# Last norm of a two-layer decoder kernel: turn the scaled feature tiles first, apply the inverse root at eviction, store in four transfers

## The chip, the cores and the metric

The kernel runs on 1 core of one Trainium2 chip. The metric is the device time of one execution in microseconds (us). The kernel before takes 2636.07 us, the median of 3 runs (2634.15 to 2638.22).

## What is computed

Two decoder layers on x of shape (1, 512, 1024), each with a SwiGLU half step, a token mixer (retention and sliding-window attention) and a second SwiGLU half step, and behind both layers a last RMS norm. Only that norm and the half step ahead of it matter here:

```python
def rmsnorm(x, gain):
    xf = x.astype(jnp.float32)
    y = xf * lax.rsqrt(jnp.mean(xf * xf, axis=-1, keepdims=True) + NORM_EPS)
    return (y * gain.astype(jnp.float32)).astype(x.dtype)
...
        x = x + 0.5 * g3[:, None, :] * swiglu(h, ffn2_w_up[l], ffn2_w_down[l])
    return rmsnorm(x, final_norm)
```

## The kernel before

**Layout.** The residual stream lives in SBUF feature by token: `XV` (sb_x_or_values) has 8 tiles of 128 features (KT = 8) by 512 tokens, fp32. The output is wanted token by feature, so the end of the kernel has to transpose: TT = 4 groups of 128 tokens, 1024 features each.

**The stage ahead of the change.** A SwiGLU half step is done in two halves. The second half of the second half step (`ffn(l, 1)`, half = 1) ends with a loop `down(j, ...)` over KT/2 = 4 pairs of output tiles, two units (s = 0, 1) a pair. A unit of the PE is 11 reduction tiles of three matmuls (lines 1433 to 1435) into bank `pA[s]` (ps_proj). DVE adds the unit's result, times the gate, into tile k = 2j + s of XV (`add_gated`, L1006). ACT squares that tile (`square`, L533), and POOL adds the squares of tiles 1 to 6 up as they come (`add_squares`, L446). In layer 0, ACT also makes the next layer's input from the tile (`scaled_hi`, L551) inside an `If`; in the last layer that `If` is skipped. Weights of the next unit are rounded by ACT (L522), and DVE makes the remainder (L853), far ahead of their use.

**The last norm before.** After the layer loop, each engine's program has a tail:

- PE: `sum_squares(6)` (L1399) is 4 matmuls against a column of ones over POOL's sum, then, once ACT has squared tile 7, 4 more over that square; each of these fp32 matmuls stands in the trace as 2 rows. The sums per token lie in `pS[:, 0:4]`.
- DVE: `rstd_of` (L894 to L902), 12 small dependent instructions, makes the inverse root for the 128 x 4 tokens, into `rstd` (sb_small).
- PE: `spread_rstd` (L1487) turns these columns into a row of 512 tokens that is the same on all partitions, in `pO` (ps_o).
- Then per tile k: DVE multiplies tile k by that row and by the norm weight (L1370) into `tbuf`, PE transposes 4 blocks of it (L1712) into `pA[k % 2]`, ACT copies the bank into `out_tok` (L825). The DVE waits for the transposes two tiles back, PE for the copy two tiles back.
- SP: two transfers (L427) of 512 features for all tokens, the first after 4 copies, the second after all 8.

```python
            for k in range(KT):
                if k >= 2:
                    dve.wait_ge(y_out, k - 1)
                g = vcols[:, GAIN_COL["final"] + k:GAIN_COL["final"] + k + 1]
                dve.scalar_tensor_tensor(tbuf[k % 2], pO[:, :], g, XV[:, k, :], ALU.mult, ALU.mult).then_inc(t_ready, 1)
```

Of the kernel before, what the change touches and what calls it, by code (L numbers as in the profile page):

```python
# [19 lines left out]
D, T, DEPTH, P = 1024, 512, 2, 128  # L20
FF = 2816
KT = D // P
TT = T // P
# [83 lines left out]
def decoder(nc, x, c, positions, norm_ffn1, norm_mix, norm_ffn2, final_norm, w_ada, b_ada,  # L107
# [5 lines left out]
    with ctx:  # L113
# [77 lines left out]
        pO = ctx.enter_context(nc.psum_tensor("ps_o", [P, T], F))  # L191
        pS = ctx.enter_context(nc.psum_tensor("ps_small", [P, T], F))
        pC, pU = pM[:, 3, :], pM[:, 2, 0:4]

# [32 lines left out]
        mg_ready, mg_hi, mg_lo = sem("mg_ready"), sem("mg_hi"), sem("mg_lo")  # L227
        y_out, o_tok, stored = sem("y_out"), sem("o_tok"), sem("stored")

# [78 lines left out]
        def in_next_layer(eng, l, f, work):  # L308

            if f == 0:  # L310
                work()
            else:
                with eng.If(l < DEPTH - 1):
                    work()

        def next_layer(l):
# [21 lines left out]
        def _(sp):  # L338
# [46 lines left out]
            with sp.Fori(0, DEPTH) as l:  # L385
# [37 lines left out]
                ffn_loads(l, 1, 1)  # L423
            for h in range(2):

                sp.wait_ge(o_tok, 4 * (h + 1))
                sp.dma_start(out[0].rearrange("(t p) d -> p t d", p=P)[:, :, 512 * h:512 * (h + 1)],  # L427
                             out_tok[:, :, 512 * h:512 * (h + 1)]).then_inc(stored, 16)
            sp.wait_ge(stored, 32)

# [82 lines left out]
        def _(act):  # L513
# [27 lines left out]
            def load_next_layers_job(l, n):  # L541
                with act.If(l < DEPTH - 1):
                    next_l = nc.s_assert_within(l + 1, 1, DEPTH - 1, skip_runtime_bounds_check_because="the last layer does not come here")
                    for s in range(2):
                        act.wait_ge(ada_used, 2 * job_no(l, JOBS + n) + s + 1)
                        act.dma_start(ada_raw[s], ada_v[next_l, n, s]).then_inc(ada_in[s], 16)

            def scaled_hi(no, k):

                act.wait_ge(gain_ready, no + 1)  # L550
                act.activation(Hhi[:, k, :], XV[:, k, :], ACT.Copy, scale=gain[:, bass.ds(k, 1)]).then_inc(gx_hi, 1)  # L551
# [51 lines left out]
            def ffn(l, f):  # L603
                name, first = FFN[f]
                for half in range(2):
# [27 lines left out]
                    def down(j, n_next, load=None):  # L633
                        end = half == 1 and isinstance(j, int) and j > 0
                        for s in range(2):
# [4 lines left out]
                            if half == 1:  # L640
                                square(3 * l + (3 if f else 1), 2 * j + s, s, bank_free[s], g0 + HALF + j + 2)
                                in_next_layer(act, l, f, lambda: scaled_hi(3 * l + (3 if f else 1), 2 * j + s))
                            if load and s == 0:
                                load(l, j)
# [53 lines left out]
            with act.Fori(0, DEPTH) as l:  # L698
# [123 lines left out]
                ffn(l, 1)  # L822
            for k in range(KT):
                act.wait_ge(y_out, k + 1)
                act.activation(out_tok[:, :, P * k:P * (k + 1)], pA[k % 2][:, :].rearrange("p (t c) -> p t c", c=P),  # L825
                               ACT.Copy).then_inc(o_tok, 1)


        @block.vector
        def _(dve):  # L830
# [533 lines left out]
            rstd_of(TT, 1.0 / D, ss_ready, 3 * DEPTH + 1)  # L1364
            dve.wait_ge(rb_ready, 4 * DEPTH + 1)
            for k in range(KT):
                if k >= 2:
                    dve.wait_ge(y_out, k - 1)
                g = vcols[:, GAIN_COL["final"] + k:GAIN_COL["final"] + k + 1]
                dve.scalar_tensor_tensor(tbuf[k % 2], pO[:, :], g, XV[:, k, :], ALU.mult, ALU.mult).then_inc(t_ready, 1)  # L1370


        @block.tensor
        def _(pe):
# [191 lines left out]
            with pe.Fori(0, DEPTH) as l:  # L1566
# [135 lines left out]
                with pe.Fori(0, KT // 2) as j:  # L1702
                    out(j)
                ffn(l, 1)
            sum_squares(3 * DEPTH)
            spread_rstd(4 * DEPTH, pO, 0).then_inc(rb_ready, 1)
            for k in range(KT):
                pe.wait_ge(t_ready, LAYER_SPLITS * DEPTH + k + 1)
                if k >= 2:
                    pe.wait_ge(o_tok, k - 1)  # L1710
                for t in range(TT):
                    last = pe.transpose(pA[k % 2][:, P * t:P * (t + 1)], tbuf[k % 2][:, P * t:P * (t + 1)], ident)  # L1712
                last.then_inc(y_out, 1)

# [19 lines left out]
```

## Time and profile before

| | us |
|---|---|
| median of 3 runs | 2636.07 (2634.15 to 2638.22) |
| the profiled execution, its own time | 2641.1 |
| its span, from the first to the last instruction | 2639.3 |
| busy in the span: PE, DVE, ACT, POOL | 2528.4, 1538.1, 868.8, 200.0 |

The span is the part of the profiled execution that the trace shows; 1.8 us of its time lie around it. All times in the rows below are microseconds from the span's start, so the tail that is changed lies at its right end, from 2617.5 to 2639.3. A duration of a matmul row is modelled and overlaps the next one's; the distance between starts tells the pace. PEclk is the granted clock of TensorE as a share of 2.4 GHz (0.50 is 1.2 GHz).

### The profile page before, as it was taken

To read this page: it belongs to the slowest core of one execution; us is meant where nothing else is said; L and a number is where in the kernel's file an instruction comes from. 1 tells how busy PE (TensorE), PEld (TensorE's weight loads), DVE (VectorE), ACT (ScalarE), POOL (GpSimd) and SP (SyncE) were. 2 spreads that over 40 slices of the span, in tenths; PEclk is the share of its full clock that TensorE was granted. 3 is DMA by queue.
4 is the path that set the end of the run, shared out by engine and by line. 5 is a ranking of instruction groups with operands and counts; after the bars stand their busy time and mean duration, and the time that the engine had idled before them with its cause. 6 is when DMAs were issued, how large, how long until landed. Compare 5 with 4: busy or idle time off the path is not lost.

```text
span 2639.3 us, 36089 instructions
## 1 busy us (share of the span) xinstructions
PE 2528.4 (96%) x11645; PEld 2064.5 (78%) x11645; DVE 1538.1 (58%) x2345; ACT 868.8 (33%) x1320; POOL 200.0 (8%) x163
## 2 busy tenths in 40 slices
PE   5999999999999999999999999998999999999998
PEld 4788887767778878888878888776777888788886
DVE  6876777566743457633477677856665445533333
ACT  2331332444432233222332222335443223331222
POOL 5100002000000040000030000200000001200001
PEclk7999999999999999999999999999999999999999
DMA  6465663311123425533336656432111343233331
GB/s 221 130 198 160 191 198 105 112 56 56 56 60 100 127 80 159 166 89 95 111 93 199 187 167 200 142 112 65 56 56 49 95 128 95 80 101 90 96 110 65
DMA packets 494953, 307.21 MB, mean 116 GB/s; under 512 B 8904, under 2 KB 488472, under 8 KB 494232
## 3 DMA queue, kind: packets, MB, share of 16 engines
q1 hardware_dynamic: 427288, 239.10, 30.7%
q10 hardware_dynamic: 67584, 67.12, 8.0%
q8 instruction: 40, 0.66, 0.1%
q14 instruction: 41, 0.34, 0.0%
HBM read 299.89 MB, written 6.29 MB: 116 GB/s over the span
## 4 chain that ended last, share of the span: by engine, by line
PE 73%; DVE 14%; ACT 5%; issue 5%; POOL 1%; DVEq 0%; DMA 0%; ACTq 0%; SPq 0%; POOLq 0%
PE ps_proj L1433 23%; PE ps_proj L1435 23%; PE ps_proj L1434 23%; ACT sb_scratch L667 2%; DVE sb_w_lo L853 2%; DVE sb_small L1122 1%; DVE sb_scratch L1119 1%; DVE sb_scratch L927 1%; DVE sb_scratch L1142 1%; ACT sb_w_hi L522 1%; DVE sb_scratch L865 1%; PE ps_mid L1637 1%; PE ps_mid L1589 1%; PE ps_mid L1591 1%; PE ps_mid L1590 1%
## 5 line engine op out<-in xcount | busy, mean ns | idle before, releaser
L1433 PE MATMUL ps_proj<-sb_a_hi,sb_w_hi 128*128 128x512 f32 x1888 | 736.9, 390 | 0.6 <-DVE sb_w_lo L853 0.5
L1435 PE MATMUL ps_proj<-sb_a_hi,sb_w_lo 128*128 128x512 f32 x1888 | 736.0, 390 | 0.0
L1434 PE MATMUL ps_proj<-sb_a_lo,sb_w_hi 128*128 128x512 f32 x1888 | 735.6, 390 | 0.0
L853 DVE TENSOR_TENSOR sb_w_lo<-sb_raw,sb_w_hi 128x1024 fp32r<-128x1024 f32 (+1 forms) x388 | 502.5, 1295 | 335.5 <-ACT sb_w_hi L522 324.5
L522 ACT ACTIVATE sb_w_hi<-sb_raw 128x1024 fp32r<-128x1024 f32 (+1 forms) x388 | 431.1, 1111 | 775.1 <-PE ps_proj L1435 735.9
L1433 PE MATMUL ps_proj<-sb_h_hi,sb_w_hi 128*128 128x512 f32 x1280 | 515.2, 402 | 13.3 <-DVE sb_w_lo L853 6.3
L1434 PE MATMUL ps_proj<-sb_h_lo,sb_w_hi 128*128 128x512 f32 x1280 | 505.3, 395 | 0.0
L1435 PE MATMUL ps_proj<-sb_h_hi,sb_w_lo 128*128 128x512 f32 x1280 | 505.3, 395 | 0.0
L1433 PEld LDWEIGHTS ps_proj<-sb_a_hi,sb_w_hi 128*128 128x128 f32 x1888 | 355.1, 188 | 74.9 <-issue 1.8
L1435 PEld LDWEIGHTS ps_proj<-sb_a_hi,sb_w_lo 128*128 128x128 f32 x1888 | 355.2, 188 | 74.5
L1434 PEld LDWEIGHTS ps_proj<-sb_a_lo,sb_w_hi 128*128 128x128 f32 x1888 | 355.0, 188 | 73.3
L1433 PEld LDWEIGHTS ps_proj<-sb_h_hi,sb_w_hi 128*128 128x128 f32 x1280 | 244.8, 191 | 77.8 <-issue 19.8
L1435 PEld LDWEIGHTS ps_proj<-sb_h_hi,sb_w_lo 128*128 128x128 f32 x1280 | 244.3, 191 | 52.6
L1434 PEld LDWEIGHTS ps_proj<-sb_h_lo,sb_w_hi 128*128 128x128 f32 x1280 | 245.1, 191 | 50.3
L865 DVE SCALAR_TENSOR_TENSOR sb_scratch<-sb_scratch,sb_c_act 128x256 f32<-128x256 f32 x448 | 227.8, 509 | 16.0
L446 POOL TENSOR_TENSOR sb_scratch<-sb_scratch 128x512 f32<-128x512 f32 x42 | 68.9, 1641 | 1871.5 <-ACT sb_scratch L533 1870.6
L1006 DVE SCALAR_TENSOR_TENSOR sb_x_or_values<-ps_proj,sb_half_gate,sb_x_or_values 128x512 f32 (+1 forms) x80 | 60.0, 750 | 204.3 <-PE ps_proj L1435 202.6
L1029 DVE TENSOR_TENSOR sb_scratch<-sb_scratch,ps_proj 128x512 f32<-128x512 f32 x80 | 55.0, 688 | 177.6 <-PE ps_proj L1435 177.4
L614 ACT ACTIVATE sb_scratch<-ps_proj 128x512 f32<-128x512 f32 x80 | 48.0, 600 | 309.8 <-PE ps_proj L1435 309.8
L920 DVE SCALAR_TENSOR_TENSOR sb_h_lo<-sb_x_or_values,sb_gain,sb_h_hi 128x512 fp32r<-128x512 f32 (+1 forms) x48 | 69.0, 1445 | 8.8 <-ACT sb_h_hi L551 8.6
L667 ACT ACTIVATE sb_scratch<-sb_scratch,sb_small 128x256 f32<-128x256 f32 x128 | 63.2, 495 | 0.0
L1589 PE MATMUL ps_mid<-sb_w_hi,sb_h_hi 128*128 128x512 f32 x128 | 53.0, 414 | 9.9 <-ACT sb_x_or_values L735 7.6
(160 smaller groups left out, 1829.9 us busy)
## 6 DMA issues: line engine op xcount, KB each, us to landing
sb_raw<-in_ffn_w_up SPq DMA_DIRECT2D x176, 512.0 KB, 3.8
sb_scratch<-in_w_ada ACTq DMA_DIRECT2D x128, 512.0 KB, 4.3
sb_raw<-in_w_in SPq DMA_DIRECT2D x100, 512.0 KB, 3.8
sb_raw<-in_ffn_w_down SPq DMA_DIRECT2D x64, 704.0 KB, 4.5
sb_raw<-in_w_branch_swa SPq DMA_DIRECT2D x16, 512.0 KB, 3.6
sb_raw<-in_w_branch_ret SPq DMA_DIRECT2D x16, 512.0 KB, 3.6
sb_raw<-in_w_out SPq DMA_DIRECT2D x16, 512.0 KB, 3.5
sb_scratch<-in_w_ada SPq DMA_DIRECT2D x14, 512.0 KB, 8.2
```

Source lines behind the costliest of these rows:

```text
L446: pool.tensor_tensor(square_sum, square_sum, squares[:, k % 2, :], ALU.add).then_inc(sq_used, 1)
L522: act.activation(Whi[s][:, 0:n], raw[s][:, 0:n], ACT.Copy).then_inc(hi_ready, 1)
L667: last = act.activation(p, p, ACT.Exp, bias=neg_m[w][:, n:n + 1], scale=HD ** -0.5, accum_out=row_sum[w][:, n:n + 1])
L853: dve.tensor_tensor(Wlo[s][:, 0:n], raw[s][:, 0:n], Whi[s][:, 0:n].bitcast(F), ALU.subtract).then_inc(lo_ready, 1)
L865: ins = dve.scalar_tensor_tensor(ada_acc, ada_raw[s][:, k % 4, :], col, ada_acc, ALU.mult, ALU.add)
L920: dve.scalar_tensor_tensor(Hlo[:, k, :], XV[:, k, :], gain[:, bass.ds(k, 1)], Hhi[:, k, :].bitcast(F), ALU.mult, ALU.subtract).then_inc(gx ...
L1006: dve.scalar_tensor_tensor(XV[:, m, :], pA[s][:, :], half_gate[:, bass.ds(m, 1)], XV[:, m, :], ALU.mult, ALU.add).then_inc(bank_free[s], 1)
L1029: dve.tensor_tensor(work, side, pA[1][:, :], ALU.mult).then_inc(bank_free[1], 1)
L1433: pe.matmul(bank, Whi[s][:, w], hi, start=first, stop=False)
L1434: pe.matmul(bank, Whi[s][:, w], lo, start=False, stop=False)
L1435: return pe.matmul(bank, Wlo[s][:, w], hi, start=False, stop=last)
L1589: pe.matmul(pM[:, t, :], Hhi[:, k, tok], Whi[s][:, w], start=(k == 0), stop=False)
```

## The change

- ACT multiplies each finished feature tile by the norm weight, in place, right behind its square, in the loop of the last layer (`final_scale`, inside a new `If`).
- PE transposes tiles 0 to 3 for all four token groups into the four banks of ps_mid ahead of the sums of squares, and tiles 4 to 7 behind them, into four other banks (`last_banks`: ps_proj0, ps_proj1, ps_o, ps_small). The last of these holds the sums, so PE waits for the inverse root before it writes there. `spread_rstd` and the pass of DVE over the tiles ahead of the transposes are gone.
- A row of the banks is now a token, and the inverse root a number per partition: DVE evicts the first 512 features of each token group times `rstd`, ACT the last 512.
- SP stores each token group, 128 rows of 1024 features, as soon as both halves are there: four transfers in the place of two.

```diff
+        last_banks = [pA[0], pA[1], pO, pS]
...
+        def in_last_layer(eng, l, work):
+
+            with eng.If(l > DEPTH - 2):
+                work()
...
-            for h in range(2):
-
-                sp.wait_ge(o_tok, 4 * (h + 1))
-                sp.dma_start(out[0].rearrange("(t p) d -> p t d", p=P)[:, :, 512 * h:512 * (h + 1)],
-                             out_tok[:, :, 512 * h:512 * (h + 1)]).then_inc(stored, 16)
-            sp.wait_ge(stored, 32)
+            for n in range(TT):
+
+                sp.wait_ge(o_first, n + 1)
+                sp.wait_ge(o_last, n + 1)
+                sp.dma_start(out[0].rearrange("(t p) d -> p t d", p=P)[:, n, :], out_tok[:, n, :]).then_inc(stored, 16)
+            sp.wait_ge(stored, 16 * TT)
...
+            def final_scale(k):
+
+                act.activation(XV[:, k, :], XV[:, k, :], ACT.Copy, scale=vcols[:, bass.ds(GAIN_COL["final"] + k, 1)]).then_inc(z_ready, 1)
+
...
                                 square(3 * l + (3 if f else 1), 2 * j + s, s, bank_free[s], g0 + HALF + j + 2)
                                 in_next_layer(act, l, f, lambda: scaled_hi(3 * l + (3 if f else 1), 2 * j + s))
+                                if f:
+                                    in_last_layer(act, l, lambda: final_scale(2 * j + s))
...
-            for k in range(KT):
-                act.wait_ge(y_out, k + 1)
-                act.activation(out_tok[:, :, P * k:P * (k + 1)], pA[k % 2][:, :].rearrange("p (t c) -> p t c", c=P),
-                               ACT.Copy).then_inc(o_tok, 1)
+            act.wait_ge(rstd_ready, 4 * DEPTH + 1)
+            for n in range(TT):
+                act.wait_ge(y_last, n + 1)
+                act.activation(out_tok[:, n, T:2 * T], last_banks[n][:, :], ACT.Copy, scale=rstd[:, n:n + 1]).then_inc(o_last, 1)
...
-            dve.wait_ge(rb_ready, 4 * DEPTH + 1)
-            for k in range(KT):
-                if k >= 2:
-                    dve.wait_ge(y_out, k - 1)
-                g = vcols[:, GAIN_COL["final"] + k:GAIN_COL["final"] + k + 1]
-                dve.scalar_tensor_tensor(tbuf[k % 2], pO[:, :], g, XV[:, k, :], ALU.mult, ALU.mult).then_inc(t_ready, 1)
+            dve.wait_ge(rstd_ready, 4 * DEPTH + 1)
+            for n in range(TT):
+                dve.wait_ge(y_first, n + 1)
+                dve.tensor_scalar(out_tok[:, n, 0:T], pM[:, n, :], rstd[:, n:n + 1], None, ALU.mult).then_inc(o_first, 1)
...
+            def turn(bank, n, k, first):
+
+                return pe.transpose(bank[:, P * (k - first):P * (k - first + 1)], XV[:, k, P * n:P * (n + 1)], ident)
+
+            half = KT // 2
+            for k in range(half):
+                pe.wait_ge(z_ready, k + 1)
+                for n in range(TT):
+                    last = turn(pM[:, n, :], n, k, 0)
+                    if k == half - 1:
+                        last.then_inc(y_first, 1)
             sum_squares(3 * DEPTH)
-            spread_rstd(4 * DEPTH, pO, 0).then_inc(rb_ready, 1)
-            for k in range(KT):
-                pe.wait_ge(t_ready, LAYER_SPLITS * DEPTH + k + 1)
-                if k >= 2:
-                    pe.wait_ge(o_tok, k - 1)
-                for t in range(TT):
-                    last = pe.transpose(pA[k % 2][:, P * t:P * (t + 1)], tbuf[k % 2][:, P * t:P * (t + 1)], ident)
-                last.then_inc(y_out, 1)
+            for s in range(2):
+                pe.wait_ge(bank_free[s], LAYER_GATED * DEPTH + 1)
+            for n in range(TT):
+                if n == TT - 1:
+
+                    pe.wait_ge(rstd_ready, 4 * DEPTH + 1)
+                for k in range(half, KT):
+                    pe.wait_ge(z_ready, k + 1)
+                    last = turn(last_banks[n], n, k, half)
+                last.then_inc(y_last, 1)
```

How the change moves instructions shows on PE, at the end of its program, behind the last unit. A row is an instruction with the semaphores it waits for; the 128x1 rows (L1399, then L1409) are the sums, ps_o the spread root, the others transposes. Before, the transposes of ps_proj all stand behind the sums:

```order
L1399 MATMUL ps_small<-sb_consts,sb_scratch 128x1 [waits sq_ready]
L1399 MATMUL ps_small<-sb_consts,sb_scratch 128x1 x3
L1487 MATMUL ps_o<-sb_consts,sb_small 128x128 [waits rstd_ready]
L1487 MATMUL ps_o<-sb_consts,sb_small 128x128 x3
L1712 MATMUL ps_proj<-sb_consts,sb_scratch 128x128 [waits t_ready]
```

Now, in the same place, from the first transpose behind the last unit:

```order
L1717 MATMUL ps_mid<-sb_consts,sb_x_or_values 128x128 [waits z_ready]
L1717 MATMUL ps_mid<-sb_consts,sb_x_or_values 128x128 x3
L1409 MATMUL ps_small<-sb_consts,sb_scratch 128x1 [waits sq_used]
L1409 MATMUL ps_small<-sb_consts,sb_scratch 128x1 x3
L1409 MATMUL ps_small<-sb_consts,sb_scratch 128x1 [waits sq_ready]
L1409 MATMUL ps_small<-sb_consts,sb_scratch 128x1 x3
L1717 MATMUL ps_proj<-sb_consts,sb_x_or_values 128x128 [waits z_ready,bank_free1,bank_free0]
L1717 MATMUL ps_proj<-sb_consts,sb_x_or_values 128x128 [waits z_ready] x7
L1717 MATMUL ps_o<-sb_consts,sb_x_or_values 128x128 [waits z_ready] x4
L1717 MATMUL ps_small<-sb_consts,sb_x_or_values 128x128 [waits z_ready,rstd_ready]
L1717 MATMUL ps_small<-sb_consts,sb_x_or_values 128x128 [waits z_ready] x3
```

The first two of these rows stand four times over, 16 transposes ahead of the sums; 12 more have moved between the sums and the root, and 4 are left behind the root.

The second place is ACT, in the code of the last pair of tiles (L539 is the square, was L533; L561 was L551). Now:

```order
L539 ACTIVATE sb_scratch<-sb_x_or_values 128x512 [waits sq_used]
L314 COMPARE_AND_BRANCH
L560 REGISTER_ALU
L561 ACTIVATE sb_h_hi<-sb_x_or_values,sb_gain 128x512 [waits gain_ready]
L314 UNCONDITIONAL_BRANCH
L319 COMPARE_AND_BRANCH
L556 ACTIVATE sb_x_or_values<-sb_x_or_values,sb_vector_cols 128x512
L319 UNCONDITIONAL_BRANCH
```

The last three of these rows are new: a second branch, the scaling of the tile, and the way back.

## Rows read from the trace of the kernel before

**Rows 1.** The page: span, busy time (us, share, instructions), and the chain by engine.

```profile
span 2639.3 us, 36089 instructions
PE 2528.4 (96%) x11645; PEld 2064.5 (78%) x11645; DVE 1538.1 (58%) x2345; ACT 868.8 (33%) x1320; POOL 200.0 (8%) x163
...
PE 73%; DVE 14%; ACT 5%; issue 5%; POOL 1%; DVEq 0%; DMA 0%; ACTq 0%; SPq 0%; POOLq 0%
```

**Rows 2.** Timeline of the tail: start, duration, engine, line, operation, count [idle before <-releaser].

```profile
2617.52 0.39 PE L1435 MATMUL ps_proj<-sb_a_hi,sb_w_lo 128*128 128x512 f32 x1
2617.75 0.95 PE L1399 MATMUL ps_small<-sb_consts,sb_scratch 128*128 128x1 f32 x8
2618.82 0.63 ACT L533 ACTIVATE sb_scratch<-sb_x_or_values 128x512 f32<-128x512 f32 x1 [6.84 <-DVE sb_x_or_values L1006]
2619.50 1.05 PE L1399 MATMUL ps_small<-sb_consts,sb_scratch 128*128 128x1 f32 x8 [0.81 <-ACT sb_scratch L533]
2620.59 0.16 DVE L894 TENSOR_SCALAR sb_small<-ps_small 128x4 f32<-128x4 f32 x1 [1.89 <-PE ps_small L1399]
...
2622.99 2.08 PE L1487 MATMUL ps_o<-sb_consts,sb_small 128*128 128x128 f32 x8 [2.43 <-DVE sb_small L902]
2625.10 1.41 DVE L1370 SCALAR_TENSOR_TENSOR sb_scratch<-ps_o,sb_vector_cols,sb_x_or_values 128x512 f32<-128x512 f32 x2 [2.17 <-PE ps_o L1487]
...
2632.02 0.66 PE L1712 MATMUL ps_proj<-sb_consts,sb_scratch 128*128 128x128 f32 x4
2632.02 1.29 ACT L825 ACTIVATE sb_scratch<-ps_proj 128x512 f32<-128x512 f32 x2 [0.21 <-PE ps_proj L1712]
2633.34 0.39 SPq L427 DMA_DIRECT2D out<-sb_scratch  x1
```

**Rows 3.** The lines of the transposes and of the stores, each alone: ns min/median/max, first and last start.

```profile
L1712 PE MATMUL ps_proj<-sb_consts,sb_scratch x32: 272/329/476, 2625.9 to 2632.4; 128*128 128x128 f32 x32
L427 SPq DMA_DIRECT2D out<-sb_scratch x2: 388/388/389, 2630.3 to 2633.3; - x2
DMA to landing us min/median/max: 4.8/5.2/5.6
```

**Rows 4.** Windows of the tail: length, busy (rows) of PE, PEld, DVE, ACT, POOL, PEclk, DMA share, GB/s.

```profile
2623.00:2625.00 2.00, 2.00 (x8) 1.76 (x8) 0.00 (x0) 0.00 (x0) 0.00 (x0) 0.50 0.00 0
2628.00:2629.00 1.00, 1.00 (x6) 0.86 (x7) 0.66 (x1) 0.51 (x1) 0.00 (x0) 0.50 0.00 0
2631.20:2631.60 0.40, 0.27 (x2) 0.28 (x3) 0.40 (x2) 0.39 (x1) 0.00 (x0) 1.00 0.84 317
2634.00:2634.40 0.40, 0.00 (x0) 0.00 (x0) 0.00 (x0) 0.00 (x0) 0.00 (x0) 1.00 0.42 138
2635.00:2636.00 1.00, 0.00 (x0) 0.00 (x0) 0.00 (x0) 0.00 (x0) 0.00 (x0) 1.00 1.00 367
2637.40:2637.80 0.40, 0.00 (x0) 0.00 (x0) 0.00 (x0) 0.00 (x0) 0.00 (x0) 0.50 0.07 26
```

**Rows 5.** DMA from 2630 to 2639.3: packets and bytes by queue.

```profile
q1 hardware_dynamic: 1056, 2.10, 60.9%
q8 instruction: 1, 0.02, 0.6%
```

**Rows 6.** Evictions of 128x512 out of PSUM, all of the kernel, by line and shape.

```profile
L1147 DVE COPY sb_scratch<-ps_mid 128x512 f32<-128x512 f32 x32 | 21.9, 684 | 2.0 <-PE ps_mid L1551 2.0
L825 ACT ACTIVATE sb_scratch<-ps_proj 128x512 f32<-128x512 f32 x8 | 4.8, 598 | 9.1 <-PE ps_proj L1712 8.8
```

**Rows 7.** Timeline of ACT in the same loop of layer 0, where the first `If` is taken.

```profile
1305.13 1.39 ACT L522 ACTIVATE sb_w_hi<-sb_raw 128x1408 fp32r<-128x1408 f32 x1 [4.96 <-PE ps_proj L1435]
1306.42 0.61 ACT L533 ACTIVATE sb_scratch<-sb_x_or_values 128x512 f32 x1
1306.94 0.71 ACT L551 ACTIVATE sb_h_hi<-sb_x_or_values,sb_gain  x1
```

**Rows 8.** DMA issues of the kernel: count, KB each, median us from issue to landing.

```profile
sb_raw<-in_ffn_w_up SPq DMA_DIRECT2D x176, 512.0 KB, 3.8
sb_raw<-in_w_out SPq DMA_DIRECT2D x16, 512.0 KB, 3.5
```

**Rows 9.** Window of the transposes of x at the start, with the load of x under way.

```profile
16.00:18.00 2.00, 0.50 (x3) 0.10 (x1) 1.95 (x2) 0.00 (x0) 1.91 (x2) 1.00 1.09 348
```

More of the change, by code:

```diff
@@ L227, in decoder @@
         mg_ready, mg_hi, mg_lo = sem("mg_ready"), sem("mg_hi"), sem("mg_lo")
-        y_out, o_tok, stored = sem("y_out"), sem("o_tok"), sem("stored")
+        z_ready, y_first, y_last, o_first, o_last, stored = (sem(n) for n in ("z_ready", "y_first", "y_last", "o_first", "o_last", "stored"))
         carrier = {"pool": sem("pool_carrier"), "dve": sem("dve_carrier")}
```

## Prediction, made before the changed kernel was timed

> **What bounds the kernel now.** I read the page first, then the chain of waits, then the timeline of the tail. The page [rows 1] shows PE busy 96% of a span of 2639.3 us and 73% of the chain on it: the body is a stream of matmuls in which DVE, ACT and POOL hide. The change leaves that stream alone except for one ACT instruction a unit, so its worth must be read from the tail, where PE no longer streams. The last product of the last unit starts at 2617.52 [rows 2], so the tail is some 21.5 us, 0.8% of the kernel, and no edit there can win more than a part of that.
>
> In the timeline [rows 2] the tail is one chain. ACT squares the last tile from 2618.82; the second half of the sums runs 2619.50 to 2620.55; the inverse root's twelve small DVE steps start at 2620.59 and end when PE can start the spread, at 2622.99; the spread takes 2.08; then eight tiles go through DVE, PE and ACT from 2625.10, and the last copy ends at 2633.31 (2632.02 + 1.29). The last store is issued at 2633.34 and lands 5.6 later [rows 3], at 2638.94; the span closes 0.36 behind that. During the spread and the first tiles TensorE is granted 0.50 [rows 4], 1.2 GHz, after PE stood still for 2.43 us [rows 2], so that this stretch is slow twice.
>
> **The sum.** All times are on this trace's clock.
>
> *Ahead of the sums.* Sixteen transposes now stand between the last product and the sums. Four of them took 0.66 at full clock [rows 2], one's modelled duration being 0.27 [rows 3], so their pace is (0.66 - 0.27) / 3 = 0.13 and sixteen take 2.1. PE came here at full clock and has no pause. The eight first rows of the sums, which before started at 2617.75 and took 0.95 [rows 2], now start at 2619.85 and end at 2620.8. By then the square of tile 7 is there (before, the second half started on it at 2619.50), so the second half starts at 2620.8: 1.3 us later than before. Before, PE stood still for 0.81 here and that is the only cover the sixteen have. Bounds: the pace of the sums' rows, 0.12 (16 x 0.12 = 1.9), and the median modelled duration 0.33 of a transpose [rows 3] (5.3). I take 0.13, the nearest row: same operation, full clock, no waits inside the four. It is a loss either way.
>
> *The root.* Twelve steps as before. They start at 2620.59 and whoever waits for them goes on at 2622.99; with 1.3 added, that is 2624.3.
>
> *Removed.* The spread (2.08), the first DVE pass, and the eight-tile pipeline. From the root to the end of the last copy were 2633.31 - 2622.99 = 10.3 us; what follows stands in their place.
>
> *The scaling on ACT.* One ACTIVATE a tile, 0.71 by the twin that scales a tile in layer 0 [rows 7]. There the square starts at 1306.42 and the scaling 0.52 later, with a taken branch between them. ACT idles 6.84 ahead of the last square [rows 2] and 4.96 ahead of a weight split [rows 7], so eight of these cost nothing; without that cover they would cost PE 0.7 a unit. For tile 7 it runs 2619.34 to 2620.05, and PE first needs that tile behind the sums, at about 2621.9 + 3 x 0.13. The second branch I bound by nothing and by one more 0.5; both stay under the 2 us of slack.
>
> *Twelve transposes behind the sums* run 2621.9 to 2623.5, under the root's steps: free. With 1.6 us of work there PE is still for only 0.8, so I do not expect the clock to fall; if it fell, the last four would take some 0.9 in place of 0.66, and they are needed only by ACT's fourth eviction, three evictions (1.8) behind the root. Free too.
>
> *Eviction.* Four by DVE, four by ACT, side by side. An eviction of this size costs DVE 0.684 and ACT 0.598 [rows 6]; a per-partition scale on ACT may make it 0.71 [rows 7], a two-operand DVE eviction has a pace of 0.70 [rows 2] (two in 1.41). I take 0.69. The first token group is complete at 2624.3 + 0.7 = 2625.0, the fourth at 2624.3 + 4 x 0.69 = 2627.1.
>
> *Stores.* Before, the first transfer was issued at 2630.3 [rows 3] and its data moved from 2631.26 (share 0.84 in the window from 2631.20 [rows 4]), 0.93 behind. So data move from 2625.9 now. All is 2.10 MB [rows 5], at 367 GB/s in a full window [rows 4]: 5.7 us, ended at 2631.6. The fourth transfer is issued at 2627.1, long before the first three have drained, so the engines never starve; before, there was a dip between the two (138 GB/s from 2634.0 [rows 4]). The rate for rows of 4 KB in place of 2 KB is not shown for stores; the load of x, which has such rows, moved at 348 [rows 9] (6.0 us), and I take 367, for the same direction. What follows the data: the first transfer's end at 2631.26 + 1.05 / 0.367 = 2634.1 and landed at 2635.1, 1.0 behind; the second's ended at 2637.1 and landed at 2638.94, 1.8 behind, with a single engine still at work (share 0.07 of 16, 26 GB/s [rows 4]) after an instruction fetch crossed the stores [rows 5]. I take the middle, 1.4, and keep 1.0 and 1.8 as ends.
>
> *Sum.* 2631.6 + 1.4 + 0.36 = 2633.4 for the span, against 2639.3: 5.9 us less. The profiled execution took 2641.1, 5.0 more than the median of the runs, and 1.8 of that lie outside the span; I take the difference over to the median: 2636.07 - 5.9 = 2630.2. Read the other way round: 10.3 us from root to last copy become 2.8, a gain of 7.5, of which the late sums take back 1.3; evictions end 6.2 us sooner. From there to the last landing were 5.6 us and are now 5.9, since all 2.1 MB, and no longer half of them, are still to be moved when the first group is ready. What ends last is then the drain of the stores.
>
> **Rivals.**
>
> 1. *The turns ahead of the sums cost more than their pace.* At 0.33 each they take 5.3, the second half of the sums starts at 2624.0 and all behind it is 4.5 late in place of 1.3: saving 5.9 - 3.2 = 2.7, time 2633.4. For it: no stretch of sixteen transposes stands in the tail, and the operand is now the residual tile. Against: the four of [rows 2] are the same instruction. Chance 0.13, with times from 2631.5 up.
>
> 2. *The stores are slower than taken*: 348 GB/s and a fetch crossing them again, 0.3 + 0.4 more, with evictions at 0.75: saving 5.0, time 2631.0. The trace has both numbers. Chance 0.18.
>
> 3. *Slower: four transfers on one queue pay their fixed part one after the other.* Place: SP's queue from 2625.0. A load of 512 KB lands 3.5 to 3.8 after its issue [rows 8]; a store of 1024 KB after 4.8 to 5.6 [rows 3], less 1.4 for the half of the data: 3.4 to 4.2. Four in a row from 2625.0 make 2638.6 to 2641.8, plus 0.36: from 0.3 less to 2.9 more than before, 2635.7 to 2639.0, at the middle 2637.3. It decides from 3.5 us each. Against it: the second transfer's data were moving from about 2634.3, before the first landed at 2635.1. Chance 0.04.
> The Trainium skill speaks for this one: DMA: Bandwidth & Descriptors, Rules for kernel authors, asks for at least 1 MiB per DMA for full bandwidth, and its section Anatomy of one DMA gives a fit (for transfers issued from GpSimd) of 2.0 us plus the bytes over 436 GB/s; taken one after the other, an estimate from that page is 4 x 3.2 = 12.8 us for these four and 2 x 4.4 = 8.8 for the two. By that serial reading the changed span would end near 2638.2. The two stores of this trace took 8.6 us from first issue to last landing, but overlapped, which the serial reading does not allow; so I keep the rule as rival 3 and not in the sum.
>
> 4. *The scaling on ACT reaches the stream.* If the second branch made ACT late by more than its 5 us of idle time a unit, PE would wait on weights in the last loop. The first branch costs nothing visible [rows 7]. Chance 0.02, a loss of some microseconds.
>
> **How the numbers follow.** The sum's case has 0.63, own range 2628.5 to 2631.8 (the low ends of turns, landing and rate together save 7.0; the medians of two kernels may each be off by a microsecond, as the runs before lie 4 us apart). Rivals 1 and 2 reach to 2633.4. The range 2627.8 to 2633.4 leaves out the slow rivals and the tails. About 0.2% (5.3 us) is what a measurement of this kernel tells from no change, so faster means under 2630.8. The sum's case gives faster in five of six, rival 2 in two of five, rival 1 hardly: 0.61. Slower by over 0.2% needs rivals 3 or 4 at their ends: 0.03. The rest, 0.36, is the same.
>
> **What would show it.** Right: the sums' second half at about 2620.8, DVE's first root step at 2621.9, DVE's first eviction at 2624.3, four stores issued 0.7 apart from 2625.0, data without a dip at 360 to 370 GB/s, TensorE at 1.00 through the last transposes, the span's end at 2633 to 2634; ACT's weight splits in the last loop still behind an idle time of about 5. Wrong: sums starting after 2621.5 (rival 1), a store whose data wait for the landing of the one before (rival 3), PE idle behind L865 in the last loop (rival 4), a span that ends less than 4 us sooner.

## The result, and the profile after

The first set of 8 runs each has the changed kernel at 2626.71 us (2625.19 to 2628.05) and the kernel before at 2637.09 us (2634.15 to 2641.01): ratio 0.9961, 95% interval 0.995 to 0.9972. Two more sets of the same kernel, made with the experiments below, gave 0.9967 (0.9956 to 0.9979) and 0.9975 (0.9966 to 0.9984). So the change wins, by 0.25% to 0.39%, 6.6 to 10.3 us. The forecast was 5.9 us, range 2627.8 to 2633.4; the first set's median lies 1.1 us below that range.

The page of the changed kernel: span, then busy time by engine.

```profile
span 2623.8 us, 36097 instructions
...
PE 2515.4 (96%) x11637; PEld 2055.3 (78%) x11637; DVE 1533.1 (58%) x2341; ACT 870.0 (33%) x1324; POOL 199.8 (8%) x163
```

This span is 15.5 us shorter than that of [rows 1], while the medians differ by 10.4 and the last norm was expected to give 5.9. The two profiled executions lie on different sides of their medians: the one before 4.0 us above (2641.1 against 2637.09), the changed one 1.1 us below (2625.6 against 2626.71), which is the whole 5.1 between 15.5 and 10.4. Where the time went is read from the timeline of the tail (columns as in [rows 2]):

```profile
2595.30 1.38 ACT L528 ACTIVATE sb_w_hi<-sb_raw 128x1408 fp32r<-128x1408 f32 x1 [4.96 <-PE ps_proj L1445]
...
2609.83 0.39 PE L1445 MATMUL ps_proj<-sb_a_hi,sb_w_lo 128*128 128x512 f32 x1
...
2610.06 1.91 PE L1717 MATMUL ps_mid<-sb_consts,sb_x_or_values 128*128 128x128 f32 x16
...
2611.12 0.63 ACT L539 ACTIVATE sb_scratch<-sb_x_or_values 128x512 f32<-128x512 f32 x1 [6.22 <-DVE sb_x_or_values L1018]
2611.66 0.70 ACT L556 ACTIVATE sb_x_or_values<-sb_x_or_values,sb_vector_cols 128x512 f32<-128x512 f32 x1
...
2613.69 0.16 DVE L906 TENSOR_SCALAR sb_small<-ps_small 128x4 f32<-128x4 f32 x1 [2.67 <-PE ps_small L1409]
...
2616.06 1.26 ACT L838 ACTIVATE sb_scratch<-ps_proj,sb_small 128x512 f32<-128x512 f32 x2 [3.69 <-DVE sb_small L914]
2616.06 2.73 DVE L1380 TENSOR_SCALAR sb_scratch<-ps_mid,sb_small 128x512 f32<-128x512 f32 x4
...
2616.84 2.90 SPq L434 DMA_DIRECT2D out<-sb_scratch  x4
```

The last product starts at 2609.83; before it started at 2617.52 [rows 2]. So 7.7 of the 15.5 us lie ahead of the last norm, where the two programs differ by one branch and one ACT instruction a unit, and 7.8 in the tail, which went from 21.8 us to 14.0. I call the stretch up to the start of the last product the body and what follows the tail, and count the tail's times from there.

**The tail.** Sixteen turns, then the sums, put the root's first step at 3.9 (before 3.1). The root is ready at 6.2, both evictions start at once, four on DVE take 2.73, the first store is issued at 7.0 and the span ends at 14.0. In the loop ahead of it ACT's weight split (L528) still starts behind 4.96 us of idle time, so the scaling of the tiles hides there. The clock and the stores in windows of the same trace:

```profile
2613.00:2614.00 1.00, 1.00 (x11) 1.00 (x12) 0.28 (x2) 0.00 (x0) 0.00 (x0) 1.00 0.00 0
2616.00:2617.00 1.00, 0.66 (x4) 0.42 (x4) 0.96 (x3) 0.94 (x2) 0.00 (x0) 1.00 0.00 0
2617.00:2618.00 1.00, 0.00 (x0) 0.00 (x0) 1.00 (x2) 1.00 (x3) 0.00 (x0) 1.00 0.32 127
2619.00:2620.00 1.00, 0.00 (x0) 0.00 (x0) 0.00 (x0) 0.00 (x0) 0.00 (x0) 1.00 1.02 401
2622.80:2623.20 0.40, 0.00 (x0) 0.00 (x0) 0.00 (x0) 0.00 (x0) 0.00 (x0) 0.50 0.18 62
```

TensorE was granted 1.00 through its last transpose, where before it had 0.50 under the spread and the first tiles (from 5.0 to 11.9 us) and 1.00 again for the last ones [rows 4]. Data move from 2617.68 (share 0.32 of that microsecond; 7.85 behind the last product), at 401 GB/s where before it was 367 [rows 4], and end all together in the window from 2622.8, at about 2623.0 (13.2).

**The body.** What differs there at four places is the clock. The same products of the second half step of layer 1 in both kernels; here before:

```profile
2028.30 0.39 PE L1434 MATMUL ps_proj<-sb_a_lo,sb_w_hi 128*128 128x512 f32 x1
2028.52 0.52 PE L1435 MATMUL ps_proj<-sb_a_hi,sb_w_lo 128*128 128x512 f32 x1
2028.84 0.63 PE L1433 MATMUL ps_proj<-sb_a_hi,sb_w_hi 128*128 128x512 f32 x1
2029.27 0.63 PE L1434 MATMUL ps_proj<-sb_a_lo,sb_w_hi 128*128 128x512 f32 x1
2029.69 0.63 PE L1435 MATMUL ps_proj<-sb_a_hi,sb_w_lo 128*128 128x512 f32 x1
```

and here in the changed kernel:

```profile
2022.32 0.39 PE L1444 MATMUL ps_proj<-sb_a_lo,sb_w_hi 128*128 128x512 f32 x1
2022.55 0.39 PE L1445 MATMUL ps_proj<-sb_a_hi,sb_w_lo 128*128 128x512 f32 x1
2022.78 0.39 PE L1443 MATMUL ps_proj<-sb_a_hi,sb_w_hi 128*128 128x512 f32 x1
2023.01 0.39 PE L1444 MATMUL ps_proj<-sb_a_lo,sb_w_hi 128*128 128x512 f32 x1
```

Starts lie 0.43 apart in the first and 0.23 in the second: the windows around them (2028 to 2032 before, 2022 to 2026 after) have PEclk 0.58 and 1.00. The same holds at three other places: 438 to 445 before (0.51) against 436 to 443 after (0.98), 543 to 549 (0.72) against 538 to 544 (1.00), and 1715 to 1722 (0.74) against 1711 to 1718 (1.00). It does not go one way everywhere: from 748 to 756 the changed kernel has 0.79, where the kernel before has 1.00 from 752 to 762. Up to the last product TensorE was at 0.50 for 102.4 us before and for 88.7 in the changed kernel; half of the difference, 6.9 us, is near the 7.7. Whether this belongs to the change is the first question to the experiments.

### The profile page after: what moved, and what is told of

Its sections match the earlier page's. It is cut to its first block, busy times and chain, and to the rows that moved or that the text cites. A ratio compares the mean times of both kernels' runs of the same rounds, so it can differ in the third digit from the quotient of the medians.

```text
span 2623.8 us, 36097 instructions
## 1 busy us (share of the span) xinstructions
PE 2515.4 (96%) x11637; PEld 2055.3 (78%) x11637; DVE 1533.1 (58%) x2341; ACT 870.0 (33%) x1324; POOL 199.8 (8%) x163
## 4 chain that ended last, share of the span: by engine, by line
PE 72%; DVE 15%; ACT 5%; issue 5%; POOL 1%; DMA 1%; DVEq 1%; ACTq 0%; SPq 0%; POOLq 0%
PE ps_proj L1443 23%; PE ps_proj L1445 22%; PE ps_proj L1444 22%; ACT sb_scratch L679 2%; DVE sb_w_lo L865 2%; DVE sb_small L1134 2%; DVE sb_scratch L1131 1%; DVE sb_scratch L939 1%; DVE sb_scratch L1154 1%; DVE sb_scratch L877 1%; ACT sb_w_hi L528 1%; PE ps_mid L1647 1%; PE ps_mid L1599 1%; DVE sb_scratch L1179 1%; PE ps_mid L1600 1%
## 5 line engine op out<-in xcount | busy, mean ns | idle before, releaser
L528 ACT ACTIVATE sb_w_hi<-sb_raw 128x1024 fp32r<-128x1024 f32 (+1 forms) x388 | 430.6, 1110 | 770.1 <-PE ps_proj L1445 730.6
```

The lines of the kernel that those rows point to most:

```text
L528: act.activation(Whi[s][:, 0:n], raw[s][:, 0:n], ACT.Copy).then_inc(hi_ready, 1)
```

## The experiments

Each row below is one profiled execution, beside the ratio of 6 to 12 timed ones to the kernel before. All tail times count from the start of the last product.

| kernel | last product | root's first step | first store issued | span's end | TensorE at 0.50 in the tail before its last transpose | ratio to before (95%) |
|---|---|---|---|---|---|---|
| before | 2617.52 | 3.1 | 12.8 | 21.8 | yes | 1 |
| before again | 2612.97 | 3.1 | 12.8 | 21.4 | yes | 0.9997 (0.9988 to 1.0006) |
| scale only | 2615.57 | 3.1 | 12.8 | 20.3 | yes | 0.9995 (0.9986 to 1.0004) |
| old tail awake | 2613.49 | 3.1 | 11.0 | 19.7 | no | 0.9996 (0.9987 to 1.0005) |
| changed | 2609.83 | 3.9 | 7.0 | 14.0 | no | 0.9961 (0.995 to 0.9972) |
| changed again | 2610.44 | 3.9 | 7.0 | 14.0 | no | 0.9967 (0.9956 to 0.9979) |
| changed, third | 2614.22 | 3.9 | 7.0 | 14.0 | no | 0.9975 (0.9966 to 0.9984) |
| turns behind | 2613.65 | 3.1 | 7.6 | 14.5 | yes | 0.9965 (0.9953 to 0.9977) |
| two stores | 2612.83 | 3.9 | 7.7 | 14.7 | no | 0.9975 (0.9966 to 0.9985) |
| half rows | 2609.51 | 3.9 | 7.7 | 15.0 | no | 0.9972 (0.9961 to 0.9982) |
| 8 turns ahead | 2611.39 | 3.1 | 6.2 | 14.9 | no | 0.9974 (0.9964 to 0.9984) |
| 8 turns ahead, again | 2612.55 | 3.1 | 6.2 | 13.2 | no | 0.997 (0.996 to 0.9981) |

### The two kernels again, unchanged

> The kernel before, unchanged, as a second profile and as a measure of what two sets of the same kernel differ by. Theory T (the change works in the tail alone, 7.8 us there; the other 7.7 us between the two profiled spans lie in the body and come from the granted clock of TensorE, which differs from one execution to the next): the tail from the last product to the span's end is again 21.5 to 22 us (20.5 if no instruction fetch crosses the stores), the body differs from 2617.5 us by some microseconds in either direction, and its difference is half the difference in time at 0.50 clock; the time is within 0.1% of the kernel before. Rival R (the body is really slower before): the body is again at 2616 to 2619, where that of the changed kernel is near 2610.

> The changed kernel, unchanged, as a second profile. Theory T: tail again 14.0 us within 0.3, body anywhere between 2609 and 2618 us by its clock, time 8 to 10 us under the kernel before. Rival R: body again at 2610 within 1.5, time 10.4 us under it.

> The changed kernel a third time, beside the version with 8 turns ahead, for what the two are worth against each other and against the kernel before. Theory T (all of the gain is in the tail): tail 14.0 us, time 7.6 to 8.5 us under the kernel before; the 10.4 us of the first set were partly luck of the clock in the body. Rival R (something beyond the tail is faster): 9.5 us or more again.

The tail repeats to 0.4 us before and to less than 0.1 us after; the body does not. The unchanged kernel before has its last product at 2617.52 and at 2612.97, the changed one at 2609.83, 2610.44 and 2614.22: within each kernel the body scatters over 4.4 to 4.6 us, and the two overlap. The expectation that the bodies of one kernel differ by half their difference in time at 0.50 did not hold. Up to the last product the kernel before was at 0.50 for 102.4 and 99.0 us, which would make 1.7 us and not 4.6; the changed one was so for 88.7, 99.0 and 99.0 us, and the last two differ by 3.8 all the same. Where their distances arise can be read: in the pair of the kernel before between 400 and 480 us, in that of the changed one for the most part between 1680 and 1760, two of the places where the changed kernel also gained on the one before. So these stages scatter whatever the kernel, but the time at 0.50 alone does not give the amount, and what else plays a part stays open.

Rival R (a body that is really faster) asked for 2610 within 1.5 each time and for 9.5 us or more in the third set; the third profile has 2614.22 and the third ratio, 0.9975, is 6.6 us. Theory T gave 8 to 10 us for the second set (0.9967, 8.7 us) and 7.6 to 8.5 for the third, which came out below that. The mean of the three ratios is 0.9968, 8.5 us. The tail explains 7.4 to 7.8 of it by these profiles, and 6.3 where no instruction fetch crosses the stores in either kernel (below). What the remaining 0.7 to 2.2 us are, these runs can't say; the three sets differ by 3.7 among themselves. A small gain in the body is not excluded: over the twelve profiles of the table the last product starts at 2614.9 in the mean of the four with the old tail and at 2611.8 in the mean of the eight with the new one, though the two groups overlap.

### The scale on ACT alone

```diff
+            def final_scale(k):
+
+                act.activation(XV[:, k, :], XV[:, k, :], ACT.Copy, scale=vcols[:, bass.ds(GAIN_COL["final"] + k, 1)]).then_inc(z_ready, 1)
...
+                                if f:
+                                    in_last_layer(act, l, lambda: final_scale(2 * j + s))
...
-                g = vcols[:, GAIN_COL["final"] + k:GAIN_COL["final"] + k + 1]
-                dve.scalar_tensor_tensor(tbuf[k % 2], pO[:, :], g, XV[:, k, :], ALU.mult, ALU.mult).then_inc(t_ready, 1)
+                dve.wait_ge(z_ready, k + 1)
+                dve.tensor_tensor(tbuf[k % 2], pO[:, :], XV[:, k, :], ALU.mult).then_inc(t_ready, 1)
```

> The kernel before with one part of the change alone: ACT scales each tile by the norm weight inside the loop of the last layer, in the new branch; the old tail multiplies by the spread root only. Theory T: the scale and its branch hide in ACT's idle time; tail 21.5 to 22 us (the DVE pass per tile is 0.69 in place of 0.75, hidden behind PE), time within 0.1% of the kernel before. Rival R: the part of the change that lies in the body brings 2.6 us or more of the gain, time 2634.5 or less where the kernel before has 2637.

Ratio 0.9995 (0.9986 to 1.0004) and the last product at 2615.57: the only part of the change that lies in the body brings or costs nothing clear of the noise, and rival R, which asked for 2634.5 or less, had 2638.11. That is the second witness against it. The tail was shorter than expected, 20.3 in place of 21.5 to 22, with the first store issued at 12.8 as ever. The difference lies at the end of the stores; the experiment with eight turns ahead shows what it is.

### The old tail, with PE kept busy under the root

```diff
             sum_squares(3 * DEPTH)
+            for n in range(20):
+                pe.transpose(pM[:, n % 2, 0:P], ident, ident)
             spread_rstd(4 * DEPTH, pO, 0).then_inc(rb_ready, 1)
```

> The kernel before with 20 transposes of the identity, read by nobody, between the sums and the spread, so that PE does not stand still under the inverse root. Theory T2: the clock stays at 1.00 through the tail, the spread takes 1.1 in place of 2.08 and each of the first tiles 0.75 in place of 0.98, the tail is 19.5 to 20 us where the kernel before has 21.4 to 21.8: 1.9 us of the change's 7.6 are clock, 5.7 are work and stores. Rival (the old tail is bound by DVE, clock or not): tail above 21.

PE's timeline of this kernel, with the spread (L1487) behind the added transposes (L1707):

```profile
2616.38 2.38 PE L1707 MATMUL ps_mid<-sb_consts 128*128 128x128 f32 x20
2618.96 1.16 PE L1487 MATMUL ps_o<-sb_consts,sb_small 128*128 128x128 f32 x8 [0.20 <-DVE sb_small L902]
```

The spread takes 1.16 where it took 2.08 [rows 2], the window from 2618 to 2620 has PEclk 1.00, and the first store is issued at 10.95 in place of 12.81. As expected, 1.9 us of the old tail were clock, and the rival, a tail above 21, falls with 19.7. So of the 5.9 us by which the changed kernel starts its data earlier (13.7 against 7.85), 1.9 are clock and 4.0 are work taken off the path. The whole kernel gained too little for its timing to tell (ratio 0.9996, up to 0.9987).

### All turns behind the sums

```diff
+            sum_squares(3 * DEPTH)
             for k in range(half):
                 pe.wait_ge(z_ready, k + 1)
                 for n in range(TT):
                     last = turn(pM[:, n, :], n, k, 0)
                     if k == half - 1:
                         last.then_inc(y_first, 1)
-            sum_squares(3 * DEPTH)
```

> The changed kernel with all 32 transposes behind the sums of squares, none ahead. Theory T: the sums' second half waits for the last square only (2.0 us behind the last product, as before), the inverse root starts 3.1 us behind the last product in place of 3.9, the 28 transposes (0.11 us each, 3.1 us) outlast the root by 0.7 us, but only ACT's first evictions wait for them by less than 0.1 us; the tail is 13.2 us, 0.8 less, time 0.8 less than the changed kernel's. Rival L (the sixteen turns ahead of the sums were free, since the last square is late anyway): no gain, tail 14.0; or more, if ACT's evictions now wait for the turns.

Half of the expectation held: the root's first step is back at 3.1. But the tail is 14.5, 0.6 longer than with the turns ahead. The clock fell to 0.50 3.6 us behind the last product, in the midst of the turns. The windows of this kernel:

```profile
2616.00:2617.00 1.00, 1.00 (x11) 1.00 (x11) 0.25 (x2) 0.18 (x1) 0.00 (x0) 1.00 0.00 0
2617.00:2618.00 1.00, 1.00 (x8) 1.00 (x7) 0.83 (x6) 0.00 (x0) 0.00 (x0) 0.64 0.00 0
2618.00:2619.00 1.00, 1.00 (x7) 1.00 (x6) 0.83 (x6) 0.00 (x0) 0.00 (x0) 0.50 0.00 0
```

The first sixteen turns took 2.98 us in place of 1.91. ACT's timeline shows who paid:

```profile
2620.46 1.28 ACT L838 ACTIVATE sb_scratch<-ps_proj,sb_small 128x512 f32<-128x512 f32 x2 [4.28 <-PE ps_proj L1717]
```

DVE started its evictions at 2619.09, ACT 1.37 later, since its bank was not turned. The first store was issued at 7.6 in place of 7.0. I had costed these turns at full clock without asking whether it would last. Turning ahead of the sums costs the root 0.8 us, and here it was the better order by the profile; by time (0.9965) the two can't be told apart.

Why the clock fell is not shown. PE had stood still for 0.80 us ahead of the last square, but it did so in the old tail awake too. There the second half of the sums and the transposes behind it start as far behind the last product as here (1.98 and 2.89), the transposes follow each other at the same 0.11, and the clock stayed at 1.00:

```profile
2617.00:2618.00 1.00, 1.00 (x12) 1.00 (x10) 0.83 (x6) 0.00 (x0) 0.00 (x0) 1.00 0.00 0
```

This window lies 3.5 to 4.5 us behind that kernel's last product. So the pause does not decide it alone. Nor is the moment of a fall fixed by the program: in the three profiles of the changed kernel the clock falls 10.7, 10.7 and 8.4 us behind the last product, when PE has long finished. What stands is that it held to the last transpose in all seven profiles with 16 or 8 turns ahead of the sums' second half and fell in the only one with none.

### Eight turns ahead, twenty under the root

```diff
+            pe.wait_ge(sq_used, ADDED * (3 * DEPTH + 1))
+            sums(square_sum, 0)
             for k in range(half):
+                if k == 2:
+                    pe.wait_ge(sq_ready, KT * 3 * DEPTH + KT)
+                    sums(squares[:, 1, :], 1).then_inc(ss_ready, 1)
                 pe.wait_ge(z_ready, k + 1)
...
-            sum_squares(3 * DEPTH)
```

Here `sums` is the inner loop of `sum_squares`, one of its two parts.

> The changed kernel with the first half of the sums right behind the last product, 8 transposes in the wait for the last square, the second half of the sums, and 20 transposes under the inverse root. Theory T2 (the sixteen turns ahead cost the root 0.8 us, and what punished turning everything behind the sums was the clock, which fell to 0.50 because PE stood still 0.8 us more): PE now stands still for less than 0.3 us up to the root, the clock stays at 1.00 to the last transpose, the root starts 3.1 us behind the last product, the tail is 13.2 us (0.8 less than the changed kernel's 13.96), time 0.8 less. Rival C (the clock falls whenever long matmuls give way to short ones for long enough, turns or not): it falls here too, about 3.6 us behind the last product, and the tail is 14.2 to 14.6.

> The version with 8 turns ahead of the second half of the sums, again. Its first profile had the root 0.8 us earlier and the clock at 1.00, but a 16 KB instruction fetch crossed the stores and one DMA engine ended 1.4 us behind the rest. Theory T3 (where that fetch falls differs between executions): the root again starts 3.1 us behind the last product and data 7.1 us behind it; if no fetch crosses the stores, the tail is 13.2 us, otherwise 14.9 again; time within 0.05% of the changed kernel's, at best 0.8 us less. Rival P (the place of the fetch belongs to the program): the fetch crosses again, tail 14.9 and time about 1 us above the changed kernel's.

PE does the first half of the sums, fills the wait for the last square with 8 turns, and has the root started at 3.1 and the first store issued at 6.2, both times, with the clock at 1.00 to the last transpose. So rival C falls. Theory T2 had the root and the clock right; its tail of 13.2 came the second time only, the first was 14.9. The two profiles differ only in what follows. The first, DMA from 2617 to 2626.3 (40 slices: busy tenths, then GB/s, then the queues' packets, MB and share of 16 engines):

```profile
GB/s 0 0 0 0 0 0 352 423 335 405 370 423 352 440 335 352 440 159 18 423 388 440 370 458 370 370 458 388 423 388 71 35 18 35 18 35 0 0 0 0
...
q1 hardware_dynamic: 576, 2.10, 57.2%
q8 instruction: 1, 0.02, 1.1%
```

The second, from 2617 to 2625.7:

```profile
GB/s 0 0 0 0 0 0 0 0 0 0 0 0 433 395 358 452 414 377 415 433 358 414 414 339 452 414 377 414 452 358 396 433 433 395 395 320 0 0 0 0
...
q1 hardware_dynamic: 576, 2.10, 60.9%
```

In the first an instruction fetch of 16 KB crossed the stores and held one of the 16 engines (1.1% of 16 engines over 9.3 us are 1.6 us). At the end of the data one engine is behind by six slices of 0.23 us, 1.4 us, alone at about 26 GB/s. In the second there is no fetch, and the data end at once. The tails are 14.9 and 13.2: rival P is refuted, theory T3 gave both numbers. The lone engine makes 1.4 of these 1.7 us. The other 0.3 is the gap in the first row (159 and 18 GB/s): one of the four issues took 2.01 us there, at the time of the fetch, so that the last store was issued 3.4 us behind the first in place of 2.0, as the queue's rows show, first profile and second:

```profile
2617.61 3.81 SPq L434 DMA_DIRECT2D out<-sb_scratch  x4
2618.77 2.90 SPq L434 DMA_DIRECT2D out<-sb_scratch  x4
```

That the fetch held up the issue is likely from the times, but not shown.

The same tail of a single engine stands in [rows 4] at 2637.4 with the fetch of [rows 5], and in the profiles of before again and old tail awake; in the profile of scale only no fetch crossed, and its tail is 1.2 to 1.5 shorter than those of the kernel before. So between two profiles without a fetch the old tail and the new one are 20.3 and 14.0 us, 6.3 apart; the rest of the 7.4 to 7.8 are fetches that crossed in both profiles of the kernel before and in none of the three of the changed one. A fetch crossed in three of four profiles with the old tail and in one of eight with the new; whether the new tail makes it rarer is open. By time this version (0.9974 and 0.997) can't be told from the changed kernel; by its profile without a fetch it is 0.8 us shorter.

### Two stores, and rows of 2 KB

```diff
-            for n in range(TT):
+            for n in range(0, TT, 2):
 
-                sp.wait_ge(o_first, n + 1)
-                sp.wait_ge(o_last, n + 1)
-                sp.dma_start(out[0].rearrange("(t p) d -> p t d", p=P)[:, n, :], out_tok[:, n, :]).then_inc(stored, 16)
-            sp.wait_ge(stored, 16 * TT)
+                sp.wait_ge(o_first, n + 2)
+                sp.wait_ge(o_last, n + 2)
+                sp.dma_start(out[0].rearrange("(t p) d -> p t d", p=P)[:, n:n + 2, :], out_tok[:, n:n + 2, :]).then_inc(stored, 16)
+            sp.wait_ge(stored, 16 * TT // 2)
```

> The changed kernel with two transfers of two token groups each (1 MB, rows of 4 KB) in the place of four. Theory T: data start 0.7 us later and then move at 400 GB/s or more as in the changed kernel, since the row's length and not the size of a transfer sets the rate; tail 14.6 to 14.8. Rival S (large transfers move faster or land sooner, which pays for the later start): tail 14.0 or less.

```diff
-            for n in range(TT):
-
-                sp.wait_ge(o_first, n + 1)
-                sp.wait_ge(o_last, n + 1)
-                sp.dma_start(out[0].rearrange("(t p) d -> p t d", p=P)[:, n, :], out_tok[:, n, :]).then_inc(stored, 16)
+            for n in range(0, TT, 2):
+                for h, done in enumerate((o_first, o_last)):
+                    sp.wait_ge(done, n + 2)
+                    sp.dma_start(out[0].rearrange("(t p) d -> p t d", p=P)[:, n:n + 2, T * h:T * (h + 1)],
+                                 out_tok[:, n:n + 2, T * h:T * (h + 1)]).then_inc(stored, 16)
```

> The changed kernel with four transfers of 512 KB again, but each of two token groups by 512 features, so that rows are 2 KB as in the kernel before. Theory W (rows of 4 KB move faster than rows of 2 KB): the rate is 365 to 375 GB/s again in place of 405, the start 0.7 us later, tail 15.1 to 15.4. Rival F (the faster drain was the absence of an instruction fetch among the stores, not the row): rate above 395, tail 14.5 to 14.8.

DMA of two stores, from 2619 to 2627.5, and of half rows, from 2617 to 2625, in 40 slices each:

```profile
GB/s 0 0 0 0 0 0 0 0 0 0 0 308 443 405 366 463 405 366 424 386 347 386 463 366 405 463 405 366 463 366 386 386 424 424 386 270 0 0 0 0
```

```profile
GB/s 0 0 0 0 0 205 369 379 379 348 389 420 359 379 410 328 369 369 410 359 389 369 369 389 410 358 359 440 358 379 389 379 358 72 0 0 0 0 0 0
```

Both start data 0.7 later than the changed kernel, as expected. Two stores then drain in 25 slices of 0.2125 us, 5.3 us, as four do (7.85 to 13.2): the size of a transfer, 512 KB or 1 MB, makes no difference. Half rows need from the sixth to the 34th slice of 0.2 us, 5.7 us, with a mean of 378 GB/s over the full ones: rows of 2 KB cost 0.4 us of the drain. No fetch crossed either. So theory T holds, and W in its direction, with 378 GB/s and a tail of 15.0 where it gave 365 to 375 and 15.1 to 15.4. Rivals S and F fall; the lone engine is a separate effect on top of the rate. By the profiles four stores are worth 0.7 us against two, by their earlier start; the timing (0.9975 for two, 0.9961 to 0.9975 for four) can't tell it.

## Why the prediction was wrong

The forecast was a gain of 5.9 us and a time of 2630.2; measured were 10.4 and 2626.71. (The time is off by less than the gain, as the kernel before came out 1.0 us higher itself, at 2637.09.) **The mechanism of the tail held**: the sums moved back by the turns, the root's steps unchanged, both evictions starting together behind it, four stores 0.7 apart, no dip in the data, TensorE at 1.00 through the last transpose, the scale on ACT hidden. None of the four rivals happened in the profile of the changed kernel. What failed are the sizes of three terms of the tail, 1.9 of the 4.5 us by which the gain was missed, and the step from the spans to the medians, the other 2.6.

**The sum.** The tail lost 7.8 us where 5.9 were forecast. Three terms make the 1.9:

- *Ahead of the sums*: 0.13 a turn was taken from four turns; sixteen have a pace of (1.91 - 0.27) / 15 = 0.11, and the sums started at 1.97 where the forecast had 2.33. Without a break between their halves they then took 1.89 up to the root's first step in place of 2.05. That step came at 3.9 where the forecast had 4.4. 0.5 us.
- *Stores, rate*: 367 GB/s was taken over from rows of 2 KB; rows of 4 KB moved the 2.10 MB in 5.35 us in place of 5.7. 0.35 us. The load of x, at 348, had pointed the wrong way.
- *Stores, what follows the data*: 1.4 us were put in, the middle of 1.0 and 1.8, and 0.36 to the span's end. Measured, the span ends 0.8 behind the last data (2623.8 against about 2623.0). The 1.8 was for the most part one engine that was still moving data, some 1.4 us late, beside a fetch that happened to cross. I saw both rows and averaged over them, where they are two cases: one without the fetch, and one with 1.2 to 1.7 us more. 1.0 us.

The pause under the root's steps was sized too small as well, at 0.8 where PE stood still for 1.06; the clock held through it, so it cost nothing.

**The step from the profile to the median** failed as well, and by more. It put the body's difference at nothing. The difference of the spans was taken over to 2636.07, the median of three runs, as if that were good to a microsecond. The body of one and the same kernel scatters by 4.5 us between executions, in stages where the clock differs, and the first set's difference of 10.4 us came down to 8.5 over three sets. So 1.9 of the 2.6 us are scatter of the first set, and 0.7 stay open. The range allowed a microsecond for each median; at the 4 us between the three runs shown, it should have been given two on top of the bounds of the terms.

**The page against the trace.** Beside rival 3 stood the Trainium skill, DMA: Bandwidth & Descriptors, Rules for kernel authors, which asks for at least 1 MiB per DMA for full bandwidth. Where transfers follow each other on one queue the trace disagrees: four of 512 KB ran at 401 GB/s in a full microsecond, two of 1 MB drained in the same 5.3 us. What it costs to wait for one large transfer here is its later start, 0.7 us.

## What to carry to other kernels

In a tail, list what each engine waits for and ask of every wait what could fill it: a wait of PE costs twice when the clock falls in it (1.9 us in the old tail, behind a wait of 2.43), so work put into it can pay. Cost a run of short instructions at both levels of the clock. Read the end of a store by its slices: sixteen engines that stop together and one that goes on are different cases, and must not be averaged. Before a difference of two spans is taken over to medians, split it at the last common instruction; what lies ahead of it may be only the clock of that execution.

## What I had not expected of the hardware

- The time that TensorE spends at 0.50 in the body differs between executions of one kernel: 102.4 and 99.0 us in two profiles of the kernel before, 88.7, 99.0 and 99.0 in three of the changed one. The last product came between 2612.97 and 2617.52 in the one and between 2609.83 and 2614.22 in the other, and half the difference in that time does not give these distances.
- The same stretch of work on PE, with the same pause of 0.80 us in it, was followed by 0.50 at 3.6 us behind the last product in one kernel (turns behind) and stayed at 1.00 to the last transpose in another (old tail awake).
- One instruction fetch of 16 KB in the midst of stores went with one DMA engine that ended 1.2 to 1.4 us behind the other fifteen, and the span ended later by that; in one of the four profiles that have it an issue of SP took 2.01 us as well.
- Stores with rows of 4 KB moved 6% faster than with rows of 2 KB (5.35 against 5.7 us for 2.10 MB).
